# High parts of the weights in halves with the low parts directly behind them, ScalarE's order in the attention heads and HGRN changed, and the delta rule's dense steps dealt out evenly

## The edit

GpSimd makes the high part in two pieces of 128x512 instead of four of 128x256, and the low part of the same slot directly behind it, before it waits for the next slot. A one-column instruction is put between the waits and the high part. In the delta rule every place of `BESIDE` gets two k-steps, with new places `b4`, `b6` and, between the blocks of the state's recurrence, `v1` and `v2` with one k-step each; `s0`, `s1` and `a4` go from four k-steps to two. VectorE makes `bdiag` after `x1` instead of before the levels, and half-chunks of `out_e` are added one level later. ScalarE's root of q comes ahead of its copy of z. In the softmax attention the turn of v and ScalarE's high part of the last output come later. In the stick-breaking attention ScalarE's copy of the turned weights moves ahead of the `Ln` of the item two ahead (items 1 and 3), ahead of the copy of v (item 2), and stays behind for item 0. In HGRN the decay of level 6 comes ahead of the next head's logs on ScalarE, the gate's product after `joined(u, 6)` and `joined(u + 1, 0)` ahead of `to_boundary(u + 1, 1)` on VectorE.

```diff
-
-        PIECES = [slice(k, k + 2) for k in range(0, ND, 2)]
+        slot_mark, slot_marked = sb("slot_mark", [P, 2]), sem("slot_marked")
+
+        HALVES = [slice(k, k + 4) for k in range(0, ND, 4)]
+        QUARTERS = [slice(k, k + 2) for k in range(0, ND, 2)]
...
-            for k in PIECES:
+            for k in HALVES:
                 last = nc.gpsimd.tensor_scalar(w_hi[:, j, k, :], w_raw[:, j, k, :], 1.0, 1.0, ALU.mult, ALU.mult)
...
             pool.wait_ge(w_cut_hi, 4 * q + j + 1)
-            for k in PIECES:
+            for k in QUARTERS:
                 last = nc.gpsimd.tensor_tensor(w_lo[:, j, k, :], w_raw[:, j, k, :], w_hi[:, j, k, :].bitcast(F32),
...
+        def slot_free():
+
+            nc.gpsimd.tensor_tensor(slot_mark[:, 0:1], slot_mark[:, 1:2], slot_mark[:, 1:2], ALU.subtract)
+
         def cut_stream(pool):
+            nc.gpsimd.memset(slot_mark[:, 1:2], 0.0).then_inc(slot_marked, 1)
+            pool.wait_ge(slot_marked, 1)
...
                 pool.wait_ge(*loaded(0, j))
-                if j:
-                    cut_lo(pool, 0, j - 1)
                 cut_hi(0, j)
+                cut_lo(pool, 0, j)
             with pool.Fori(1, n_quads) as q:
...
                     pool.wait_ge(*done(q - 1, j))
-                    if j:
-                        cut_lo(pool, q, j - 1)
-                    else:
-                        cut_lo(pool, q - 1, 3)
+                    slot_free()
                     cut_hi(q, j)
-            cut_lo(pool, n_quads - 1, 3)
+                    cut_lo(pool, q, j)
...
                     delta_columns(v, 0)
+                    delta_betas(v, 0)
                     delta_tapped(v, 0)
...
-        BESIDE = {"s0": (0, 4), "s1": (4, 4), "a1": (8, 2), "b1": (10, 2), "a2": (12, 2), "b2": (14, 2), "a3": (16, 2),
-                  "b3": (18, 2), "a4": (20, 4), "a5": (24, 2), "b5": (26, 2), "a6": (28, 2), "w": (30, 2)}
+        BESIDE = {"s0": (0, 2), "s1": (2, 2), "a1": (4, 2), "b1": (6, 2), "a2": (8, 2), "b2": (10, 2), "a3": (12, 2),
+                  "b3": (14, 2), "a4": (16, 2), "b4": (18, 2), "a5": (20, 2), "b5": (22, 2), "a6": (24, 2), "b6": (26, 2),
+                  "w": (28, 2), "v1": (30, 1), "v2": (31, 1)}
...
                 def beside(place):
-                    first, n = BESIDE.get(place, (0, 0))
-                    for d in range(first, first + n, 2):
-                        if u < 3:
-                            dense(pe, quads["delta"] + u + 1, d // 8, x_hi, x_lo, ks=range(d % 8, d % 8 + 2))
-                        else:
-                            half_part(pe, "out_e", 0, d // 4, range(d % 4, d % 4 + 2), lambda k: (gm_lo, k + 1))
+                    first, n = BESIDE[place]
+                    if u < 3:
+                        dense(pe, quads["delta"] + u + 1, first // 8, x_hi, x_lo, ks=range(first % 8, first % 8 + n))
+                    else:
+                        half_part(pe, "out_e", 0, first // 4, range(first % 4, first % 4 + n), lambda k: (gm_lo, k + 1))
...
                         delta_q_sum(pe, u + 1)
+                    if b in (1, 2):
+                        beside(f"v{b}")
             o_sum(3)
...
                     delta_k_root(act, u + 1)
+                    delta_q_root(act, u + 1)
                     act.wait_ge(*delta_act.at(u, "z"))
                     delta_z_raw(act, u + 1)
-                    delta_q_root(act, u + 1)
                 act.wait_ge(*delta_pe.at(u, "o3"))
...
             last.then_inc(*dfront_dve("gtri"))
+
+        def delta_betas(v, u):
             for b in range(NT):
...
                     add_half(v, "out_e", 0, 0, 1.0)
-                    add_half(v, "out_e", 0, 1, 1.0)
...
                         if l == 1:
+                            delta_betas(v, u + 1)
                             delta_conv(v, u + 1, 0)
...
                             delta_conv(v, u + 1, 1)
-                        if l == 4:
-                            delta_conv(v, u + 1, 2, range(2))
                         if l == 5:
-                            delta_conv(v, u + 1, 2, range(2, 4))
+                            delta_conv(v, u + 1, 2)
                         if l == 6:
                             delta_masked(v, u + 1)
-                    elif l < 6:
-                        add_half(v, "out_e", 0, l + 1, 1.0)
+                    else:
+                        add_half(v, "out_e", 0, l, 1.0)
                     if l == 2 and u:
...
                 f.parts(pe, u, i, 0)
+                if i == 2:
+                    f.v_turn(pe, u, at_mix.at(6, "o_ln"))
                 pe.wait_ge(*at_share.at(g, "diff"))
...
                     f.k_sum(pe, u + 1, ps[1], at_mix.at(u - 1, "o_ln") if u else None)
-                if i == 1:
-                    f.v_turn(pe, u, at_mix.at(6, "o_ln"))
                 if i == 2:
...
                 if i == 1:
-                    if u:
-                        o_high(u - 1)
                     f.k_root(act, u + 1, ps[1])
...
                                      pair[g % 3][:, 0, 0:n].rearrange("p (k t) -> p k t", t=P), ACT.Copy).then_inc(at_kept, 1)
+                if i == 1 and u:
+                    o_high(u - 1)
                 if i == 0:
...
-            def soft(g):
-                if g >= N_ITEMS:
-                    return
+            def soft(g, ahead_of_ln=None):
+                if g < N_ITEMS:
+                    u, i, b, n = rising(g)
+                    buf = st_log[g % 3][:, :, 0:n]
+                    act.wait_ge(st_z, g + 1)
+                    nc.scalar.activation(buf, pair[g % 3][:, :, 0:n], ACT.Abs).then_inc(*st_soft("abs"))
+                    act.wait_ge(*st_soft.at(g, "abs"))
+                    nc.scalar.activation(buf, buf, ACT.Exp, scale=-1.0).then_inc(*st_soft("exp"))
+                if ahead_of_ln is not None:
+                    kept(ahead_of_ln)
+                if g < N_ITEMS:
+                    act.wait_ge(*st_soft.at(g, "exp"))
+                    nc.scalar.activation(buf, buf, ACT.Ln, bias=1.0).then_inc(*st_soft("ln"))
+
+            def kept(g):
                 u, i, b, n = rising(g)
-                buf = st_log[g % 3][:, :, 0:n]
-                act.wait_ge(st_z, g + 1)
-                nc.scalar.activation(buf, pair[g % 3][:, :, 0:n], ACT.Abs).then_inc(*st_soft("abs"))
-                act.wait_ge(*st_soft.at(g, "abs"))
-                nc.scalar.activation(buf, buf, ACT.Exp, scale=-1.0).then_inc(*st_soft("exp"))
-                act.wait_ge(*st_soft.at(g, "exp"))
-                nc.scalar.activation(buf, buf, ACT.Ln, bias=1.0).then_inc(*st_soft("ln"))
+                act.wait_ge(st_turn, g + 1)
+                nc.scalar.activation(st_w[:, :, 0:b + 1, b * P:(b + 1) * P],
+                                     pair[g % 3][:, :, 0:n].rearrange("p r (k t) -> p r k t", t=P), ACT.Copy
+                                     ).then_inc(st_kept, 1)
...
                     f.squared(act, "q", u + 2)
+                    kept(g)
                     f.v_natural(act, u)
...
                     f.q_root(act, u + 2, ps[1])
-                soft(g + 2)
-                act.wait_ge(st_turn, g + 1)
-                nc.scalar.activation(st_w[:, :, 0:b + 1, b * P:(b + 1) * P],
-                                     pair[g % 3][:, :, 0:n].rearrange("p r (k t) -> p r k t", t=P), ACT.Copy
-                                     ).then_inc(st_kept, 1)
+                soft(g + 2, g if i in (1, 3) else None)
+                if i == 0:
+                    kept(g)
                 if i == 0 and u < 7:
...
         hfront_act = Steps(sem("hfront_act"), ["g", "ln", "abs0", "e0"])
-        hfront_dve = Steps(sem("hfront_dve"), ["f", "k", "b", "d0", "d1", "z0"])
+        hfront_dve = Steps(sem("hfront_dve"), ["f", "k", "b", "d0", "z0", "d1"])
         hgrn_pe = Steps(sem("hgrn_pe"), ["diag", "lv0", "lv1", "v_turn", "lv2", "lv3", "k_turn", "lv4", "lv5", "ds", "lv6", "o"])
...
                     o_high(u - 1)
+                decay(u, 6)
                 if u < 3:
                     logs(u + 1)
-                decay(u, 6)
-                if u < 3:
                     plain(u + 1, "q", hg_qs[:, (u + 1) % 2, :])
...
             to_boundary(0, 0)
+            joined(0, 0)
             to_boundary(0, 1)
-            joined(0, 0)
...
                     forget(u + 1)
-                    gate(u + 1)
                 take_level(u, 4)
...
                 joined(u, 6)
+                if u < 3:
+                    gate(u + 1)
                 if u:
...
                 if u < 3:
+                    joined(u + 1, 0)
                     to_boundary(u + 1, 1)
-                    joined(u + 1, 0)
             gated(3)
```

## The program it belongs to

```python
def first_block(...):
    # layer 0
    proj = rms_norm(h) @ w_in_e
    a_out = gmlp_spatial_gate(gelu(a_uv), ...)
    b_out = gated_deltanet(b_qkv, b_z, b_beta, b_a, ...)     # 4 heads of 128, chunked delta rule
    h = h + concat([a_out, b_out]) @ w_out_e
    # layer 1
    o = diff_attention(rms_norm(h) @ w_qkv_o, ...)           # 8 heads, two softmaxes a head
    h = h + o @ w_out_o
    # after either mixer
    h = h + square(relu(rms_norm(h) @ w_mlp1)) @ w_mlp2      # 1024 -> 4096 -> 1024
    h = h + (p @ w_ple_proj) * sigmoid(rms_norm(h) @ w_ple_gate)

def second_block(...):
    # layer 0: short convolution and HGRN, 4 heads of 128
    x = x + gate1 * (mixer_conv_hgrn(mod_norm(x) @ w_in_ab, ...) @ w_out_ab)
    # layer 1: stick-breaking attention, 16 heads of 64
    z = (q @ k.T) * scale
    later = reverse_cumsum(where(mask, log_sigmoid(z) - z, 0)) - log_one_minus
    o = where(mask, exp(log_sigmoid(z) + later), 0) @ v
    x = x + gate1 * (o @ w_out_c)
    # after either mixer
    x = x + gate2 * (square(relu(mod_norm(x) @ mlp_w1)) @ mlp_w2)
```

## Where the time went without the edit

| | before |
|---|---|
| time, median of 3 runs (lowest to highest) | 2775.56 us (2768.84 to 2779.01) |
| the profiled execution's own time | 2774.07 us |
| its span | 2772.0 us |
| mean granted TensorE clock | 0.989 |
| PE matmuls, busy | 2660.4 us, 96% of the span |
| POOL (GpSimd), busy | 1998.5 us, 72% |
| DVE (VectorE), busy | 1241.1 us, 45% |
| ACT (ScalarE), busy | 796.1 us, 29% |
| chain that ended last | PE 84%, POOL 8%, DVE 3%, ACT 3%, issue 2% |

### Profiler output for the unedited kernel

How to read it: one execution, slowest core, us unless ns; L and a number is a source line. 1 busy time by engine, 2 the same in 40 slices (tenths; PEclk the granted TensorE clock), 3 DMA queues, 4 the chain that set the end, 5 groups by cost and what they waited for, 6 DMA issues and landing times.

```text
span 2772.0 us, 35626 instructions
## 1 busy us (share of the span) xinstructions
PE 2660.4 (96%) x12200; PEld 2112.7 (76%) x12200; DVE 1241.1 (45%) x1809; ACT 796.1 (29%) x1379; POOL 1998.5 (72%) x3239
## 2 busy tenths in 40 slices
PE   8999999999999999999998999999999999899999
PEld 6777778888766667878876888788887666588887
DVE  4665454342465555344334377412223776522211
ACT  4444320011235543001122154200113776311101
POOL 5543389998875558999885976688886655588885
PEclk9999999999999999999999999999999999999999
DMA  4211155663222115565332322233332211133332
GB/s 134 61 46 39 57 179 165 181 192 99 84 69 61 54 61 163 179 197 177 113 91 61 97 71 67 72 96 98 98 91 84 61 54 54 54 100 98 98 93 74
DMA packets 423044, 271.91 MB, mean 98 GB/s; under 512 B 9738, under 2 KB 408980, under 8 KB 422932
## 3 DMA queue, kind: packets, MB, share of 16 engines
q1 hardware_dynamic: 407330, 216.81, 27.3%
q10 hardware_dynamic: 15602, 53.54, 6.0%
HBM read 268.22 MB, written 2.10 MB: 98 GB/s over the span
## 4 chain that ended last, share of the span: by engine, by line
PE 84%; POOL 8%; DVE 3%; ACT 3%; issue 2%; DVEq 0%; ACTq 0%; POOLq 0%
PE ps L435 12%; PE ps L437 12%; PE ps L436 12%; PE pair L435 7%; PE pair L437 7%; PE pair L436 7%; POOL w_lo L396 5%; POOL w_hi L389 3%; PE ps L1852 3%; PE ps L1854 2%; PE ps L1853 2%; PE ps L906 2%; PE ps L908 2%; PE ps L907 2%; PE pair L1488 1%
## 5 line engine op out<-in xcount | busy, mean ns | idle before, releaser
L396 POOL TENSOR_TENSOR w_lo<-w_raw,w_hi 128x256 fp32r<-128x256 f32 x1616 | 1301.8, 836 | 741.9 <-PE ps L437 381.1
L389 POOL TENSOR_SCALAR w_hi<-w_raw 128x256 fp32r<-128x256 f32 x1616 | 708.6, 464 | 6.7 <-DMA w_raw<-in_w_in_e_dram 6.7
L435 PE MATMUL ps<-x_hi,w_hi 128*128 128x512 f32 x1040 | 426.7, 410 | 17.6 <-DVE x_lo L834 16.4
L437 PE MATMUL ps<-x_hi,w_lo 128*128 128x512 f32 x1040 | 409.7, 394 | 0.0
L436 PE MATMUL ps<-x_lo,w_hi 128*128 128x512 f32 x1040 | 409.1, 393 | 0.0
L995 ACT ACTIVATE tt<-sq 128x512 f32<-128x512 f32 x128 | 81.0, 633 | 1079.8 <-DVE sq L1033 560.0
L435 PEld LDWEIGHTS ps<-x_hi,w_hi 128*128 128x128 f32 x1040 | 197.9, 190 | 69.7 <-issue 28.0
L436 PEld LDWEIGHTS ps<-x_lo,w_hi 128*128 128x128 f32 x1040 | 198.4, 191 | 43.2 <-issue 5.8
L437 PEld LDWEIGHTS ps<-x_hi,w_lo 128*128 128x128 f32 x1040 | 197.6, 190 | 42.7
L435 PE MATMUL ps<-m_hi,w_hi 128*128 128x512 f32 x528 | 208.4, 395 | 13.6 <-POOL w_lo L396 13.3
L435 PE MATMUL pair<-x_hi,w_hi 128*128 128x512 f32 x544 | 212.2, 390 | 0.0
(11 more groups left out here) (397 smaller groups left out, 4286.2 us busy)
## 6 DMA issues: line engine op xcount, KB each, us to landing
w_raw<-in_w_mlp_dram SPq DMA_DIRECT2D x128, 512.0 KB, 4.2
w_raw<-in_mlp_w_dram SPq DMA_DIRECT2D x128, 512.0 KB, 4.0
arena<-in_ada_w_dram ACTq DMA_DIRECT2D x96, 512.0 KB, 4.2
w_raw<-in_w_in_ab_dram SPq DMA_DIRECT2D x28, 512.0 KB, 3.7
w_raw<-in_w_in_e_dram SPq DMA_DIRECT2D x24, 512.0 KB, 4.0
w_raw<-in_w_qkv_o_dram SPq DMA_DIRECT2D x24, 512.0 KB, 3.7
w_raw<-in_w_qkv_dram SPq DMA_DIRECT2D x24, 512.0 KB, 3.8
w_raw<-in_w_ple_gate_dram SPq DMA_DIRECT2D x16, 512.0 KB, 3.8
```

The lines of the kernel that those rows point to most:

```text
L389: last = nc.gpsimd.tensor_scalar(w_hi[:, j, k, :], w_raw[:, j, k, :], 1.0, 1.0, ALU.mult, ALU.mult)
L396: last = nc.gpsimd.tensor_tensor(w_lo[:, j, k, :], w_raw[:, j, k, :], w_hi[:, j, k, :].bitcast(F32), ALU.subtract)
L435: nc.tensor.matmul(bank[:, :], w_hi[:, j, k, :], hi[:, k, :], start=(k == 0), stop=False)
L437: last = nc.tensor.matmul(bank[:, :], w_lo[:, j, k, :], hi[:, k, :], start=False, stop=(k == ND - 1))
```

## A guess before measuring

TensorE, its matmuls busy for 96% of the span, was taken to set the time, with gain bounded by its waits. Terms of 13 + 5 + 7 = 25 us, taken as 19 us, gave 2756 us, range 2740 to 2774 us.

## Timing with the edit

New time over old: 0.9858, so faster.

| | before | after |
|---|---|---|
| time, median | 2774.26 us (4 runs) | 2735.88 us (4 runs) |
| ratio to before | | 0.9858, 95% interval 0.9834 to 0.9882 |
| span of the profiled execution | 2772.0 us | 2733.2 us |
| PE idle in it | 111.6 us | 86.2 us |
| PE at half the full clock in it | 61.4 us | 45.6 us |

The change made the kernel 38.4 us faster (1.4%). 2756 us was forecast, with a range of 2740 to 2774 us, so the gain was twice what was expected.

A forecast was written before the change was run, and what follows sets the result against it.

The forecast's parts named there:

- 25 us of waits: Whole kernel: TensorE waits removed, 13 us for low parts, 5 in the delta rule, 7 in the stick-breaking attention.
- The term of the MLPs: Low parts of the weights: TensorE's six waits, 13.3 us in all and at most 2.3 us each, should all go.
- 9.7 us of idle time for 5: Delta rule: k-steps in new places fill TensorE's waits there, entered in the sum as 5 us.
- the stick-breaking attention 2.6 us for 7: Stick-breaking attention: TensorE waits 7.1 + 6.9 us for ScalarE; the earlier copy should take half, 7 us.
- The step that failed: Whole kernel: the change takes no matmul away, so its gain is bounded by TensorE's waits.
- took off 6 us for waits that come back elsewhere: Whole kernel: some of the 25 us returns as waits elsewhere, so the gain was taken as 19 us.
- the order makes the low part ready 3.9 us sooner: GpSimd's low parts: no longer held back by the next slot, ready about 3.9 us sooner relative to TensorE.
- 4.8 us for GpSimd's work on a chunk: GpSimd's cuts of one chunk take 1.51 + 3.26 = 4.8 us, against TensorE's 5.4 us for a chunk.
- took 9 us off and gave 4 us back: Delta rule: new k-steps remove 9 us of waits; two thinner places at the head's start give perhaps 4 us back.
- The strongest way to the other side: Head starts expose 11 us and low parts stay late by GpSimd's rate: about 2787 us; chance of slower 0.07.
- nothing else: HGRN and the softmax attention: their changes were counted as no gain.

## Looking back

### Why the forecast was right in the sum of its waits and wrong in its size

**The main cause.** TensorE sets the time, and the change removes waits of TensorE, in two places. In the two MLPs of the first block the low parts of the weights no longer come late: 371.4 and 369.8 us became 360.6 us each, 20.0 us in all. In the delta rule, dense k-steps now stand where TensorE waited for VectorE: the stage went from 195.9 to 185.5 us and the projection behind it from 78.1 to 70.7 us, 17.8 us in all. With the delta rule's part alone the kernel took 2756.4 us against 2773.0 us, with GpSimd's part alone 2759.4 us. The MLPs moved only with the second; the delta rule's stage and the one behind it took 185.9 and 70.7 us with the first, and 195.0 and 78.3 us with the second. With GpSimd's new order and the high part left in four pieces, 194.1 and 75.1 us show that these two stages are not quite free of GpSimd.

**Waits removed: the sum was right, its terms only in part.** The forecast summed 25 us of waits. TensorE's idle time fell by 111.6 - 86.2 = 25.4 us. The term of the MLPs held, 13.2 us for 13. The delta rule with the stage behind it gave 9.7 us of idle time for 5, the stick-breaking attention 2.6 us for 7. That these two errors cancel is luck.

**The step that failed: a wait was priced at its own length.** The forecast held that the gain is bounded by TensorE's waits, because no matmul goes away. It then took off 6 us for waits that come back elsewhere (1.7 us of idle time did, in ple1, HGRN and out_ab), and added nothing. The span fell by 38.8 us, and 13.4 us of that lie inside TensorE's busy time: 2660.4 us became 2647.0 us for the same 12200 matmuls.

The greater part of this is the clock. After a wait of 2.26 us for the low part TensorE's matmuls started 0.43 us apart instead of 0.23 us, under a granted clock that stayed at its lower level, 1.2 GHz, for 3.4 us. So about half of the busy time in such a stretch is lost. TensorE was busy for 54.0 of the 61.4 us at half clock before, and for 34.9 of 45.6 us after; half of the difference is 9.6 us, an estimate. Another part is how a wait is listed. The last matmul before that wait started at 404.70 us and the next at 407.35 us, 2.65 us apart instead of 0.23 us, and the one behind it 0.36 us later. So even without the clock the wait costs about 0.3 us more than its 2.26 us. The two MLPs show both best, since their work is the same in all runs. With the six waits (13.3 us), the MLPs took 741 us where 10.2 us of half clock lay in them (the kernel before, and the delta rule's part alone), and 743 us where 13.7 us did (with nothing but the delta rule's k-steps dealt out evenly, and with nothing but the change in the attentions and HGRN); in all four kernels without the waits they took 721.2 us and had no half clock at all. So 20 us went for 13.3 us of waits. Half of the 10.2 us is 5 us of the difference of 7, and the starts of the matmuls around the six waits give the last 1.7 us. The Trainium skill, TensorE: Matmul & The Clock Gate, section Terms, puts the penalty at the throttled time times (1 - K/N), which is half of it here; the MLPs agree, with 1.5 and 2.0 us more in the two kernels that have one stretch of 3.4 us more.

The longest single stretch is behind the delta rule. The kernel before ran for 13.7 us at half clock there, from 322.3 us on, just behind a wait of 1.35 us in the state's recurrence and among shorter ones. With the delta rule's change alone there was no such stretch, and the stage took 70.7 instead of 78.1 us with only 2.0 us less idle time. In the four kernels where this wait was 1.3 to 1.4 us the stretch was 13.7 us each time; in the four where it was 0.95 us it was 3.4 us twice and absent twice. A forecast that adds up waits cannot see this piece.

**The low parts: right result, half of the mechanism.** The forecast said that the order makes the low part ready 3.9 us sooner, and that this is more than the longest wait of 2.3 us. With the order alone both MLPs took 360.6 us, though a chunk took GpSimd 5.95 us instead of 5.8 us. Where TensorE had waited 2.26 us, the low part was now done at 397.7 us and TensorE came to its chunk at 399.4 us, 1.7 us later; 2.26 + 1.7 is 3.9 us, as forecast. But with the halves alone, in the old order, the MLPs took 360.6 us too: a chunk then took 5.47 us, near TensorE's 5.4 us, and the same low part was done 1.4 us ahead. With both it was 3.3 us ahead, which gave nothing more in these stages. The forecast had no term for the halves; alone they gave 2757.1 us against 2773.0 us. It also took 4.8 us for GpSimd's work on a chunk from a place without a wait; the two chunks before the wait took 5.8 and 6.25 us.

**Why GpSimd fell behind at all.** Its slow pieces lie beside VectorE's work for the second block's modulation (line L603). Two pieces of the low part, in the timeline of the kernel before:

```profile
393.52 1.72 POOL L396 TENSOR_TENSOR w_lo<-w_raw,w_hi 128x256 fp32r<-128x256 f32 x1
...
408.85 0.73 POOL L396 TENSOR_TENSOR w_lo<-w_raw,w_hi 128x256 fp32r<-128x256 f32 x1
```

and the operation of VectorE beside the first of them, also in the timeline of the kernel before:

```profile
392.88 1.76 DVE L603 SCALAR_TENSOR_TENSOR arena<-arena,small 128x1024 f32<-128x1024 f32 x1
```

The same piece took 1.72 or 0.73 us; of 62 pieces over 1 us in the first MLP 40 overlapped most with L603, which has two inputs in SBUF, and of the 194 shorter ones only 3 overlapped it by more than 0.3 us. The kernel before holds a comparison too. Each of its four MLPs runs in four quarters of 16 chunks. L603 runs in the first three quarters of the first block's two MLPs, 14 times in each: exactly these six have a wait for a low part. In the other ten quarters it doesn't run, and the same low part was done about 4.5 us ahead. The Trainium skill, SBUF — State Buffer, section Who interferes with whom, says that a VectorE instruction with two SBUF inputs contends with a GpSimd instruction that reads SBUF, and that the order of issue decides which of them waits; the long pieces fit that. No run here took L603 away, and the loads of its inputs run only in these quarters too, so the contention itself is not shown apart from them.

The place of the six waits has a second cause. TensorE takes the first two chunks of an MLP's second product as a pair, `dense_pair(pe, (q + 2, 0), (q + 2, 1), ...)`, and starts the second after four k-steps of the first. It needs that low part 4 x 0.68 = 2.7 us sooner than if the chunks followed each other, and the waits are 2.1 to 2.3 us. Taking the pair apart was not run.

**The delta rule: one term too small, one too large.** The forecast took 9 us off and gave 4 us back for the thinner places at a head's start. Of the waits for the joined inverse and in the recurrence 10.4 us went, and the exposed wait at the start of the heads was 1.0 us, not 4 us. Idle time fell by 7.7 us in the stage and by 2.0 us in the one behind it: VectorE's and ScalarE's work there was nearly done in the time of two k-steps. With the new places and only the moves of VectorE that they need, the stage took 187.1 us, 8.8 us less than before, so the places are the main cause; the other reordering holds at most 1.2 us, which the clock can account for.

**The strongest way to the other side** was that the thin places expose 11 us and the low parts stay late. Neither happened: 1.0 us and none in the MLPs. What came back was small: in the kernel after, out_ab takes 2.4 us longer with two new waits for low parts (2.4 us) and ple1 2.3 us longer with a half-clock stretch of 13.7 instead of 6.8 us at its end. With GpSimd's part alone such losses were 8 us in all. Why the low parts are late in out_ab under the new order stays open.

**The attentions and HGRN.** The forecast counted 7 us in the stick-breaking attention and nothing else. The stage gave 3.0 us, with the waits for ScalarE's copy of the turned weights going from 7.1 to 4.5 us, and those for ScalarE's `Exp` of the weights from 6.9 to 6.7 us: the second did not move. With these parts alone the whole kernel gained 3.8 us (interval 0.05 to 0.25%).

### What to carry to other kernels

Where one engine is busy for 96% of the span, list its waits and price each at more than its length: here 13.3 us of waits in the MLPs cost 20 us, since the clock fell behind three of the six and TensorE's matmuls start later around each. Where a helper engine keeps pace by a few per cent only, a little more lead or a little less work can be enough. Measure them apart: here both together gained no more than either in the MLPs, and 7 us less over the whole kernel than the new order alone. Dealing filler work out by where the waits stand, rather than in lumps at the start, took 10 us out of the delta rule's stage, for 11.8 us of waits counted there.

### What the runs showed of the hardware

In the two MLPs, a single wait of 2.1 to 2.3 us in an otherwise gapless stream of matmuls was followed within 1.3 us by a half-clock stretch of 3.4 us in 14 of 24 cases: three of six in the kernel before and with the delta rule's change alone, four of six with only the k-steps dealt out evenly and with only the change in the attentions and HGRN. Which of the six it was varied. On GpSimd a piece of 128x512 of the high part took 684 ns on average and two pieces of 128x256 took 2 x 464 ns, so a larger piece saves about a quarter. The one-column instruction took 263 ns on average, and GpSimd's high part started behind it without a gap.
